# The chunks behind each norm with tokens standing and 256 weight columns moving, in a two-layer float32 block

**Profile.** The page is one execution under the profiler, slowest core; times in us unless marked ns, Lnnn a source line. Parts: engine busy times, 40 slices in busy tenths (PEclk is TensorE's granted clock), DMA queues, the critical chain, the costliest instruction groups (busy, mean ns, idle before and its releaser), DMA issues.

```text
span 1907.9 us, 22552 instructions
## 1 busy us (share of the span) xinstructions
PE 1514.1 (79%) x10052; PEld 1092.4 (57%) x10052; DVE 590.8 (31%) x755; ACT 434.3 (23%) x619; POOL 17.7 (1%) x60
## 2 busy tenths in 40 slices
PE   7999878676666656666566565979999999999998
PEld 7988624242221222212222122969999999799997
DVE  5656501101110101101011012463355546623545
ACT  4454200000000000000000003443243445423432
POOL 3000000000000000000000000000000000000000
PEclk9998988898878888878888878887699999967999
DMA  9434699999999999999999999322365534404560
GB/s 303 130 141 164 265 402 422 421 421 414 421 421 422 421 422 421 422 421 421 421 422 421 421 421 379 129 89 80 120 196 200 171 114 135 133 27 151 183 215 23
DMA packets 153457, 540.21 MB, mean 283 GB/s; under 512 B 8496, under 2 KB 90768, under 8 KB 103952
## 3 DMA queue, kind: packets, MB, share of 16 engines
q1 hardware_dynamic: 153344, 538.76, 72.4%
q10 hardware_dynamic: 16, 0.00, 0.0%
HBM read 537.69 MB, written 1.05 MB: 282 GB/s over the span
## 4 chain that ended last, share of the span: by engine, by line
PE 53%; DMA 36%; DVE 6%; ACT 3%; issue 2%; SPq 0%; DVEq 0%; ACTq 0%
DMA big<-in_w_dram 36%; PE bank L104 12%; PE bank L105 12%; PE bank L106 12%; PE bank L1658 9%; PE bank L559 1%; PE bank L1693 1%; PE bank L1044 1%; ACT hi_b L298 1%; PE bank L522 1%; DVE lo_b L304 1%; PE bank L1632 1%; PE bank L1639 1%; ACT wb L2081 1%; DVE lo L265 0%
## 5 line engine op out<-in xcount | busy, mean ns | idle before, releaser
L1658 PE MATMUL bank<-big,xe 128*32 128x512 f32 x2032 | 322.3, 789 | 244.3 <-DMA big<-in_w_dram 243.8
L1658 PEld LDWEIGHTS bank<-big,xe 128*32 128x32 f32 x2032 | 86.2, 139 | 477.7 <-issue 476.9
L104 PE MATMUL bank<-xT,hi_b 128*128 128x256 f32 (+1 forms) x1072 | 326.0, 304 | 7.6 <-DVE lo_b L304 5.4
L105 PE MATMUL bank<-xT,hi_b 128*128 128x256 f32 (+1 forms) x1072 | 325.4, 304 | 0.0
L106 PE MATMUL bank<-xT,lo_b 128*128 128x256 f32 (+1 forms) x1072 | 325.3, 303 | 0.0
L104 PEld LDWEIGHTS bank<-xT,hi_b 128*128 128x128 f32 x1072 | 230.9, 215 | 9.9 <-DVE lo_b L304 5.7
L105 PEld LDWEIGHTS bank<-xT,hi_b 128*128 128x128 f32 x1072 | 231.1, 216 | 0.7
L106 PEld LDWEIGHTS bank<-xT,lo_b 128*128 128x128 f32 x1072 | 231.0, 215 | 0.0
L304 DVE TENSOR_TENSOR lo_b<-raw_b,hi_b 128x2048 fp32r<-128x2048 f32 x67 | 153.3, 2291 | 173.8 <-ACT hi_b L298 173.8
L1745 DVE TENSOR_TENSOR x<-bank,x 128x512 f32<-128x512 f32 x60 | 41.5, 692 | 511.9 <-PE bank L1622 511.9
L1693 PE MATMUL bank<-big,gT 128*32 128x512 f32 x1024 | 130.6, 657 | 45.6 <-DMA big<-in_w_dram 35.8
(11 more groups left out here) (331 smaller groups left out, 1901.6 us busy)
## 6 DMA issues: line engine op xcount, KB each, us to landing
big<-in_w_dram SPq DMA_DIRECT2D x191, 2048.0 KB, 25.7
raw_b<-in_w_ffn_in_dram SPq DMA_DIRECT2D x35, 1024.0 KB, 5.1
raw<-in_w_in_dram SPq DMA_DIRECT2D x16, 1024.0 KB, 9.3
raw_b<-in_w_ffn_out_dram SPq DMA_DIRECT2D x15, 1024.0 KB, 4.8
early<-in_w_ffn_in_dram SPq DMA_DIRECT2D x9, 1024.0 KB, 5.1
raw_b<-in_b_w_in_dram SPq DMA_DIRECT2D x8, 1024.0 KB, 5.3
early<-in_w_ffn_out_dram SPq DMA_DIRECT2D x7, 1024.0 KB, 4.8
raw_b<-in_a_w_in_dram SPq DMA_DIRECT2D x5, 1024.0 KB, 13.5
```

The lines of the kernel that those rows point to most:

```text
L104: self.matmul(out, ah, bl, start=start, stop=False)
L105: self.matmul(out, ah, bh, start=False, stop=False)
L1658: last = pe.matmul(hb.t[32 * e:32 * e + 32, :], xe[:, k, 32 * e:32 * e + 32], each[e][:, r * 512:(r + 1) * 512], start=(k == 0), stop=(k = ...
```

**Old kernel.**

| what | value |
| --- | --- |
| median of 3 runs | 1909.38 us (1909.13 to 1910.35) |
| the profiled execution | 1909.22 us |
| its span, first to last instruction | 1907.9 us |
| PE busy | 1514.1 us, 79% |
| PEld busy | 1092.4 us, 57% |
| DVE busy | 590.8 us, 31% |
| ACT busy | 434.3 us, 23% |
| mean granted clock of PE | 0.87 |

**Reference program.**

```
def layer_norm(x, g, b):
    xf = x.astype(jnp.float32)
    mu = jnp.mean(xf, axis=-1, keepdims=True)
    var = jnp.mean(jnp.square(xf - mu), axis=-1, keepdims=True)
    y = (xf - mu) * lax.rsqrt(var + LN_EPS)
    return (y * g.astype(jnp.float32) + b.astype(jnp.float32)).astype(x.dtype)

x = rms_norm(x, final_norm)                      # the end of the first block
for i in range(2):
    if i == 0:
        u, v, q_mem = jnp.split(x @ a_w_in[0], [768, 1536], axis=-1)
        mix = gmlp_mixer(u, v, ...)              # norm over v, products along the tokens
    else:
        q, k, v, q_mem = jnp.split(x @ b_w_in[0], [768, 1536, 2304], axis=-1)
        mix = moba_attention(q, k, v)            # causal, 12 heads
    mem_out = memory_cross_attention(q_mem, mem, w_mem_kv[i])
    sub = jnp.concatenate([mix, mem_out], axis=-1) @ w_mix_out[i]
    x = layer_norm(ALPHA * x + sub, ln_mix_g[i], ln_mix_b[i])
    g, u = jnp.split(x @ w_ffn_in[i], 2, axis=-1)
    x = layer_norm(ALPHA * x + (jax.nn.silu(g) * u) @ w_ffn_out[i], ln_ffn_g[i], ln_ffn_b[i])
```

**Modification.** Behind the norms 0 to 3, chunks are multiplied by `rows_tile`, with a token tile standing and 256 weight columns moving. Three of them lead; the second tile is turned in the middle of the third. In the feed-forward part a fourth (u of the second pair) follows in the same form, and the f of the first two pairs, which now has tokens along its rows, is transposed (`turn_f`). All other chunks have weights standing as before. For this the chunks' order changes: v leads in both layers, and a down chunk comes one pair later.

The norm writes x itself, with gain and offset along the rows and columns, in halves of 512 (what the last norm did before); PE transposes x, and ACT casts straight out of the bank; `wb` and `onward` are gone. Gains and offsets are loaded earlier. There are 7 raw and 5 upper buffers. `turn(n, 0)` stands behind the second of tile 1's parts in `tail`, and in layer 1 w_mix_out's first chunk of attention rows moves from step 16 of the attention into `tail`.

```
-NH = 4
-NRAW = 8
+NH = 5
+NRAW = 7
...
-        for layer, (wi, order) in enumerate(((T["a_w_in_2"][0], (6, 3, 4, 5, 0, 1, 2)),
-                                            (T["b_w_in_2"][0], (9, 0, 3, 6, 1, 4, 7, 2, 5, 8)))):
+        for layer, (wi, order) in enumerate(((T["a_w_in_2"][0], (3, 4, 5, 6, 0, 1, 2)),
+                                            (T["b_w_in_2"][0], (6, 7, 8, 9, 0, 3, 1, 4, 2, 5)))):
...
-                chunks += up[i] + ([down[i - 1]] if i < self.n_f - 2 else [])
+                chunks += up[i] + ([down[i - 2]] if i < self.n_f - 1 else [])
...
+        sp.wait_ge(*s["m_used"].of(NS))
+        sp.dma_start(m.g_fin, T["final_norm"].partition_broadcast(P)).then_inc(*s["g_fin"].up("in", by=16))
         for i in range(2, NRAW):
...
-                pe.wait_ge(*s["zn"].of((n, t)))
+                pe.wait_ge(*s["x_b"].of((n, t, h)))
...
-                                        m.z3[:, t, (4 * h + i) * P:(4 * h + i + 1) * P], m.ident[:, :])
+                                        m.x3[:, t, (4 * h + i) * P:(4 * h + i + 1) * P], m.ident[:, :])
...
+        def rows_tile(b, wh, wl, n, t, midway=None):
             at = slice(t * P, (t + 1) * P)
             for c in range(KT):
+                if midway and c == KT // 2:
+                    midway()
                 pe.wait_ge(*s["xT"].of((n, t, c // 4)))
                 last = pe.mm3(b[:, t * S:(t + 1) * S], xh[:, c, at], xl[:, c, at], wh[:, c, :], wl[:, c, :],
                               c == 0, c == KT - 1)
             return last
...
-                if k == 0 and n < 4:
+                if k == 1 and n < 4:
                     turn(n, 0)
...
         def ffn(layer):
             n, name, banks = 2 * layer + 1, ("ffn", layer), {}
-            lead(n, [(across_tile, (k, layer, i), s[e]) for i in range(2) for k, e in (("g", "silu"), ("u", "f"))])
+            lead(n, [(("g", layer, 0), s["silu"]), (("u", layer, 0), s["f"]), (("g", layer, 1), s["silu"])])
+            by_rows_(("u", layer, 1), s["f"], n)
...
-            onto(banks, *part(0)[0:1], name, 0, True, part(0)[2])
+            turn_f(layer, 0)
             for i in range(2, self.n_f):
-                whole(across_tile, ("g", layer, i), s["silu"], n)
-                whole(across_tile, ("u", layer, i), s["f"], n)
-                if i < self.n_f - 2:
-                    onto(banks, *part(i - 1)[0:1], name, 0, False, part(i - 1)[2])
+                across(("g", layer, i), s["silu"], n)
+                if i == 2:
+                    turn_f(layer, 1)
+                across(("u", layer, i), s["f"], n)
+                if i < self.n_f - 1:
+                    src, _, ready = part(i - 2)
+                    onto(banks, src, name, 0, i == 2, ready)
...
-        lead(0, [(across_tile, ("qm", 0), ev)] + [(down_tile, ("v", 0, i), s["gelu"]) for i in range(3)])
+        lead(0, [(("v", 0, i), s["gelu"]) for i in range(3)])
+        across(("qm", 0), ev, 0)
...
-        lead(2, [(across_tile, ("qm", 1), ev), (across_tile, ("q", 1, 0), ev), (across_tile, ("k", 1, 0), ev),
-                 (down_tile, ("v", 1, 0), ev)])
+        lead(2, [(("v", 1, i), ev) for i in range(3)])
+        across(("qm", 1), ev, 2)
...
-        fill = {1 + 2 * (3 * (i - 1) + k): [lambda i=i, part=part, name=name: whole(part, (name, 1, i), ev, 2)]
-                for i in (1, 2) for k, (part, name) in enumerate(kinds)}
+        fill = {4 * i + 2 * k: [lambda i=i, name=name: across((name, 1, i), ev, 2)]
+                for i in range(3) for k, name in enumerate("qk")}
         fill[13] = [lambda: onto(banks1, cat, ("mix", 1), 6, True, outs)]
-        fill[16] = [lambda: onto(banks1, cat, ("mix", 1), 0, False, outs)]
         pe_attend(pe, ps, self.moba, m.ident, fill)
-        tail(3, banks1, ("mix", 1), [(cat, c0, outs) for c0 in (2, 4)])
+        tail(3, banks1, ("mix", 1), [(cat, c0, outs) for c0 in (0, 2, 4)])
...
-            if n < 4:
-                dve.tensor_scalar(m.z3[:, t, :], m.z3[:, t, :], ag[:, 0:1], r2, ALU.subtract, ALU.mult).then_inc(
-                    *s["zn"].up((n, t)))
-                return
...
-                                         ALU.mult).then_inc(*stat.up((4, t, h, "gain")))
+                                         ALU.mult).then_inc(*stat.up((n, t, h, "gain")))
```

More of the change, by code:

```diff
@@ L433, in memory_map @@
     assert m.top <= free_m
-    m.wb = [region(f"wb{i}", 512, 12 * half if i == 0 else None) for i in range(2)]
     side = free_m + 4 * D
@@ L1926, in down_tile, with lead @@
             return last
-        def lead(n, four):
+        def lead(n, three):
             got = []
-            for k, (part, name, evicted) in enumerate(four):
-                if k == 2:
-                    turn(n, 1)
+            for k, (name, evicted) in enumerate(three):
                 wh, wl, i = w.get(pe)
@@ L1936, in lead, with by_rows_ @@
                 pe.wait_ge(*b.was)
[L1937 to L1940 removed]
+                rows_tile(b.t, wh, wl, n, 0, (lambda: turn(n, 1)) if k == 2 else None)
+                got.append((name, b.t, wh, wl, i))
+            for name, b, wh, wl, i in got:
+                rows_tile(b, wh, wl, n, 1).then_inc(*s["used_b"].up(i, name))
                 ps.let(name)
[L1943 removed]
+        def by_rows_(name, evicted, n):
             wh, wl, i = w.get(pe)
@@ L2123, in root, with norm @@
             act.activation(r1, r1, ACT.Sqrt).then_inc(*s["root"].up((n, t)))
-        def norm(n, gain, off, k):
+        def norm(n):
             split()
             root(n, 0)
-            split_x(n, 0, gain, off)
-            for _ in range(k - 1):
-                split()
+            split()
+            split_x(n, 0)
+            split()
             root(n, 1)
-            split_x(n, 1, gain, off)
+            split_x(n, 1)
         w.upper(act, 2)
@@ L2137, in act_last, with squares @@
         self.act_y(NQ - 1, s["c_y"])
-        for t in range(2):
+        def squares(t):
             ss = m.tiny(f"ss_z{t}", 2)
@@ L2145, in act_last, with root_x @@
                                accum_out=ss[:, h:h + 1]).then_inc(*s["c_ss"].up((t, h)))
-        for t in range(2):
+        def root_x(t):
             r1 = m.tiny(f"r1_z{t}")
@@ L2167, in act_last @@
             root_v(t)
+        split()
+        evict(("qm", 0), m.qmT)
         def u_part(i):
@@ L2317, in dve_last @@
             dve.wait_ge(*own.now())
-            dve.wait_ge(*s["m_used"].of(NS))
-            dve.tensor_scalar(m.z3[:, t, :], m.x3[:, t, :], r2, None, ALU.mult).then_inc(*s["zn"].up((0, t)))
+            dve.wait_ge(*s["g_fin"].of("in"))
+            for h in range(2):
+                xs = m.x3[:, t, h * 512:(h + 1) * 512]
+                dve.scalar_tensor_tensor(xs, xs, r2, m.g_fin[:, h * 512:(h + 1) * 512], ALU.mult, ALU.mult).then_inc(
+                    *s["x_b"].up((0, t, h)))
+        for t, h in ((0, 0), (0, 1), (1, 0)):
+            sum_up(t, h)
+        mean_x(0)
+        sum_up(1, 1)
+        scale_x(0)
+        mean_x(1)
         lower_x(0, 0)
-        w.lower(dve, 4)
+        scale_x(1)
+        w.lower(dve, 3)
         lower_x(0, 1)
@@ L2343, in normed_v @@
                 *s["vh"].up(t))
-        for _ in range(4):
+        for _ in range(3):
             split()
@@ L2373, in dve_last @@
         split()
-        norm(1, ("mix", 0), 3)
+        norm(1, ("mix", 0))
         ffn(0)
-        norm(2, ("ffn", 0), 3)
+        norm(2, ("ffn", 0))
         for _ in range(4):
             split()
-        fill = {1 + 2 * k: [split] for k in range(6)}
-        fill.update({13: [split], 16: [split], 10: [lambda: onward(2, 0)], 12: [lambda: onward(2, 1)]})
+        fill = {2 * k: [split] for k in range(6)}
+        fill[13] = [split]
         dve_attend(dve, ps, self.moba, fill)
-        norm(3, ("mix", 1), 2)
+        norm(3, ("mix", 1))
         ffn(1)
```

190 lines of the change are left out of this document (88 added, 102 removed).

**Predicted.** PE's instruction stream and its granted clock were taken to bound most of the eleven stretches A to K behind the experts; their sum falls from 727.9 to 596.3, so 1909.4 - 131.6 = 1778 us, range 1765 to 1801, chance 0.82.

**Effect.** Run time went down by 6.8%.

The changed kernel takes **1780.05 us** (median; 1777.2 to 1781.4) against 1909.87 for the kernel before, measured beside it: a ratio of 0.9318 with an interval of 0.9302 to 0.9334, so some 130 us less. The prediction was 1778. The profiled execution has a span of 1779.3 us.

A forecast was written before the change was run, and what follows sets the result against it.

The forecast's parts named there:

- The leads: First chunks behind the four norms: 256 weight columns moving at 0.120 us a product; -9.4, -47.5, -18.6 and -47.3 us.
- B: First lead, behind norm 0: 34.8 to 25.4 us, -9.4, with 1.5 lost to a stretch at half clock.
- E: Beginning of the first feed-forward block: 78.05 us before, 30.5 after, -47.5.
- G: Lead of layer 1, behind norm 2: 43.25 to 24.6 us, -18.6.
- J: Beginning of the second feed-forward block: 77.80 us before, 30.5 after, -47.3.
- A: Norm 0, behind the experts' stage: first lead product starts at about 1187.3 instead of 1189.71, -2.4 us.
- Columns as the price: Rival on the leads: 256 columns cost twice 128, so only 9 us are left, 1901 us; chance 0.01.
- The norm: Norm on the rows at four places: -2.4, -1.4, -0.6 and +1.5 us; bounds together -8 and +10.
- D: Mixing and norm 1: two waits of 3.0 go, 1.6 of waiting left; 29.15 to 27.7 us, -1.4.
- I: Mixing and norm 3: wait of 2.25 and half clock go, 24 attention products arrive; 16.0 to 17.5 us, +1.5.
- C: Memory attention: new 5.5 wait for the memory query, old 9.57 shrinks to 1.1; 37.95 to 35.0 us, -2.9.
- H: Block attention: 24 products leave, waits grow 1.2 and 1.5; 75.45 to 72.7 us, -2.7; bounds -5.5 and +1.

The follow-up runs named there:

- e1: Changed kernel with the first three lead chunks of both feed-forward parts back to weights standing, 128 token columns moving: 1809.45 us, ratio 0.9473.
- e10: The kernel of e1 with 30 DVE copies ahead of the second tile's lower parts, so PE waits before 144 128-column products: 1848.03 us, ratio 0.9676.
- e9: Changed kernel with 14 DVE copies ahead of the second tile's lower parts in both feed-forward leads, so PE waits before 256-column products: 1792.15 us, ratio 0.9386.
- e6: Changed kernel with the norm on the rows undone for norms 1 to 3, gain and offset again by ACT on transposed blocks: 1792.31 us, ratio 0.9382.
- e4: Changed kernel with the first tile's turn back behind the first part of tile 1 in the tails, not the second: 1789.71 us, ratio 0.9364.
- e3: Changed kernel with ACT copying the memory query right behind the first root of the mixer's norm: 1782.61 us, ratio 0.9328.
- e5: The kernel of e3 with DVE's four weight splits in the memory attention moved behind first maxima and first copies of probabilities: 1772.82 us, ratio 0.9281.
- e2: Changed kernel with w_mix_out's first attention-row chunk back at step 16 of the block attention, norm 3's turn behind the tail's first part: 1782.07 us, ratio 0.9326.
- c1: The kernel of e5 plus chunk at step 16, ACT's casts ahead of exponentials, one more split, norm 3's turn behind both parts: 1764.67 us, ratio 0.9239.

**Why the prediction was right.**

**The leads.** The price of a product (0.120 in the new form) and the full clock both came out, so B, E, G and J are within 1.3 us of their terms. Of B's 1.3, the 1.5 that was put in for half clock behind A's wait did not come: that wait is 0.83, and B runs at 1.00. What the sum did not show is that the -47.5 of E and J is two things. The shape alone, measured by e1, is worth 14.7 for three chunks, so some 19 (an estimate) for the four of before. The rest, some 28, is the clock and the wait of 2.69 that lowered it. The prediction named that price, but put it on the shape alone ("the 240 matmuls with 128 columns stayed at half clock"), and it read E and J as "long without waiting for anything", where the earlier trace rows have 2.69 of PE's time idle in each. e1 and e10 show that it takes two conditions: a wait that lowers the clock, and a 128-column stream behind it that does not bring it back. Removing either is enough: e1 removes the wait and keeps the shape, e9 keeps a wait and removes the shape. The kernel before shows the same within one trace, since in G the same wait of 2.69 stands ahead of 256-column products. The windows before: G's 24 products of 256 columns behind its wait, then the 144 of 128 columns that follow there:

```profile
1549.30:1553.75 4.45, 4.44 (x24) 4.44 (x25) 0.00 (x0) 0.00 (x0) 0.00 (x0) 0.62 0.01 4
1553.75:1569.78 16.03, 16.03 (x146) 16.03 (x145) 4.58 (x2) 4.78 (x4) 0.00 (x0) 1.00 0.40 132
```

In G the clock was back when the 128-column products came, and they kept it; in E they followed the wait at once and stayed at 0.50.

Why the wait of 2.69 is gone is less settled; the prediction only had that a split (2.29) takes less time than a chunk (5.76). e6 shows that it is not due to the norm on the rows: with that undone, PE waits there for xT and not for a split. What is left is that three chunks lead and not four, the new places of DVE's splits, and the fifth upper buffer; these were not tried apart. The trace of the changed kernel points to the first. On DVE, the first of these two splits is that of the fourth chunk:

```profile
1282.43 4.48 DVE L304 TENSOR_TENSOR lo_b<-early,hi_b 128x2048 fp32r<-128x2048 f32 x2
```

It ends at some 1284.7. PE is through the first tile of three chunks at some 1282.4 (72 products of 0.120 and the turn, from 1272.78), where the old order would have had it go on to the fourth. Now it comes to that one only behind the second tile, 72 products later, at some 1291. These are estimates; no run has four chunks leading in the new order.

**Columns as the price.** e1 tests this rival directly, with 128 and 256 columns in the same program and order, both at full clock: 1809.45, where equal cost per column would have left the time as it was. The formula N / 2.4 + 2.5 ns, which the prediction took from the Trainium skill ("TensorE: Matmul & The Clock Gate", section "Back-to-back issue gap"), gives 56 ns at 128 columns, and therefore does not hold for these float32 triples, which took 111 ns; the trace decides. That section calls the formula the gap of an isolated matmul, and says itself that it counts too little at small N (81 ns measured in a stream with weight loads), so the rival used the page's formula and not its measured figure.

**The norm.** The prediction gave the four places of the norm -2.9 together; they measured -1.3 (A -2.2, D -2.4, the wait of 0.5 in F gone, I +3.8), with only I off by more than 1 (in D the wait was 0.79 and not 1.6). e6 shows that this is not what the norm on the rows is worth: undone for three norms, it costs 12.3, of which 7.8 in the new leads and 4.4 in H, where the passes for the next residual come back. In the prediction this gain lies unseen in the leads' terms, which assume that xT is ready. e4 confirms the cover argument (4.1 behind the tile's end) at norm 2, and the longer cover is worth 9.7 over three norms.

**The memory attention.** The wait for the memory query was forecast at 5.5 and measured 4.77, the one for the copies 1.1 and 0.85. C gained 4.3 and not 2.9: PE's idle time fell by 3.95 (10.19 to 6.24) and not by 2.97, and its busy time by 0.3, as less of it ran at half clock (0.87 before, 0.95 now). (The prediction's opening, that PE is busy for nearly the whole of every stretch, doesn't hold for C: 27.76 of 37.95 before.) That the new wait was only the front of a DVE chain was not said; e3 and e5 show it.

**H and I.** This step failed, and H's +1.2 lies beyond the upper bound of +1 that the prediction gave it. I took 1.2 for the lost cover and 1.5 for the splits, 2.7 of waiting. PE's idle time in H rose from 1.8 to 5.3, by 3.5, so the waits were not far from that size. But I left out their consequence, the clock: from 1557.6 to 1571 us it was granted at 0.62, which costs some 13.4 x (1.00 - 0.62) = 5 us, an estimate. With the 0.8 by which the waits were longer than reckoned, that is close to the 6.2 that H and I missed together; I itself has no wait left (19.76 of 19.76 busy). The prediction had reckoned with half clock behind the single long waits of C and of norm 3, not behind a row of short ones with small products between them:

```profile
1556.75 0.66 PE L534 MATMUL bank<-ident,p_b 128*128 128x128 f32 x4 [0.85 <-DVE cat L647]
1557.30 0.44 PE L543 MATMUL bank<-ident,o_b 128*128 128x128 f32 x2
1557.63 0.66 PE L558 MATMUL bank<-vb,pt_b 128*128 128x64 f32 x4
1558.12 0.84 PE L534 MATMUL bank<-ident,p_b 128*128 128x128 f32 x4
1558.76 1.81 PE L558 MATMUL bank<-vb,pt_b 128*128 128x64 f32 x8
```

In the last line eight products take 1.81; eight with the same tile sizes took 1.10 at 1234.47, at full clock. That the chunk at step 16 is the cover is shown by e2, and c1 agrees.

**The sum.** That the forecast came within 2 us of the measured time is in part luck: H and I missed by 6.2 one way, and the other terms, B, C and D above all, by 4.2 the other way.

**What to carry to other kernels.**

Price a matmul by its instruction as the trace shows it before counting columns: where half the columns cost the same, regroup so that twice as many move. When a wait on PE goes or comes, look at the granted clock behind it and at the shape of the stream that follows: here the same wait of 4 us cost 6 us ahead of 256-column products and 19 ahead of 144 of 128 columns. And a wait that is moved away from one instruction usually shows the next late step of the same chain: follow it on the engine that is waited for (here DVE's splits) before changing the one that waits.

**What the runs showed of the hardware that was not expected.**

A stream of 144 products with 128 moving columns kept PE busy for 30.79 of 30.79 us at a granted clock of 0.50 and did not return to full speed (e10), while a stream of twice as many, entered at full clock, stayed at 1.00 for 32.90 us (e1). And in the changed kernel, with PE busy for 12.83 of 13.40 us, after waits none of which was over 1 us, the clock stood at 0.62 in the mean.
